# A two-part, four-layer transformer in split fp32 on one core: bunches of VectorE work at MLA, GLA and GQA split or moved to ScalarE, narrow weight tiles converted at their width, opening and embedding block reordered

**Profiler page.** One profiled execution on the slowest core, in us unless ns is written; L12 is line 12 of the kernel. 1 busy time (PEld: TensorE's weight loads), 2 busy tenths in 40 slices (PEclk: granted clock), 3 DMA queues, 4 the chain that ended last, 5 costly groups with the idle time before them and its releaser, 6 DMA issues.

```text
span 1963.1 us, 25017 instructions
## 1 busy us (share of the span) xinstructions
PE 1902.7 (97%) x9121; PEld 1550.2 (79%) x9121; DVE 1251.3 (64%) x2091; ACT 987.7 (50%) x1510; POOL 127.9 (7%) x52
## 2 busy tenths in 40 slices
PE   7999999999999999999999999999989999999997
PEld 6787888888787888887777887888777778878885
DVE  6756673547756673557568667665675686676656
ACT  5445554444445654444643656454546346564544
POOL 0000018200000018200000000000000000000000
PEclk9999999999999999999999999999989999999999
DMA  7544555556544565654634455646444444555562
GB/s 226 161 118 130 171 186 179 182 183 186 166 119 129 182 191 174 183 183 136 191 111 122 130 160 161 200 143 223 147 132 150 125 128 129 169 173 174 177 202 93
DMA packets 167500, 315.33 MB, mean 161 GB/s; under 512 B 12282, under 2 KB 20172, under 8 KB 167252
## 3 DMA queue, kind: packets, MB, share of 16 engines
q1 hardware_dynamic: 166784, 312.01, 51.9%
q10 hardware_dynamic: 596, 1.73, 0.2%
HBM read 312.65 MB, written 1.05 MB: 160 GB/s over the span
## 4 chain that ended last, share of the span: by engine, by line
PE 85%; DVE 8%; ACT 4%; issue 2%; DMA 1%; ACTq 0%; DVEq 0%
PE acc L563 73%; PE mix L530 4%; DVE lo L1437 2%; PE mix L623 2%; ACT hi L1035 1%; PE mix L844 1%; PE mix L611 1%; PE mix L592 1%; PE mix L832 1%; PE mix L813 1%; DVE x L1537 0%; PE mix L800 0%; DVE proj L1623 0%; PE mix L772 0%; ACT junk L1110 0%
## 5 line engine op out<-in xcount | busy, mean ns | idle before, releaser
L1035 ACT ACTIVATE hi<-raw 128x1024 fp32r<-128x1024 f32 x600 | 633.6, 1060 | 566.5 <-PE acc L563 525.6
L1437 DVE TENSOR_TENSOR lo<-raw,hi 128x1024 fp32r<-128x1024 f32 x552 | 666.4, 1226 | 218.5 <-ACT hi L1035 201.1
L563 PE MATMUL acc<-hi,xTh 128*128 128x512 f32 (+3 forms) x1760 | 698.4, 397 | 23.3 <-DVE lo L1437 11.4
L563 PE MATMUL acc<-hi,xTl 128*128 128x512 f32 (+3 forms) x1760 | 681.2, 387 | 0.0
L563 PE MATMUL acc<-lo,xTh 128*128 128x512 f32 (+3 forms) x1760 | 680.7, 387 | 0.0
L563 PEld LDWEIGHTS acc<-hi,xTh 128*128 128x128 f32 x1760 | 335.3, 191 | 104.3 <-issue 36.0
L563 PEld LDWEIGHTS acc<-hi,xTl 128*128 128x128 f32 x1760 | 335.4, 191 | 67.2
L563 PEld LDWEIGHTS acc<-lo,xTh 128*128 128x128 f32 x1760 | 336.1, 191 | 60.1
L563 PE MATMUL acc<-hi,hTh 128*128 128x512 f32 x432 | 172.0, 398 | 0.0
L1007 POOL TENSOR_TENSOR lo<-raw,hi 128x1024 fp32r<-128x1024 f32 x48 | 127.7, 2688 | 672.1 <-ACT hi L1035 672.1
L563 PE MATMUL acc<-hi,hTl 128*128 128x512 f32 x432 | 171.2, 396 | 0.0
(11 more groups left out here) (224 smaller groups left out, 1603.5 us busy)
## 6 DMA issues: line engine op xcount, KB each, us to landing
raw<-in_w_in SPq DMA_DIRECT2D x200, 512.0 KB, 3.7
raw<-in_w_ffn_in SPq DMA_DIRECT2D x80, 512.0 KB, 4.2
raw<-in_w_mlp_up SPq DMA_DIRECT2D x64, 512.0 KB, 3.8
raw<-in_w_mlp_down SPq DMA_DIRECT2D x64, 512.0 KB, 4.6
raw<-in_w_ffn_out SPq DMA_DIRECT2D x44, 512.0 KB, 4.3
raw<-in_w_out SPq DMA_DIRECT2D x32, 512.0 KB, 4.2
raw<-in_w_o_gla SPq DMA_DIRECT2D x16, 512.0 KB, 3.7
raw<-in_w_o_attn SPq DMA_DIRECT2D x16, 512.0 KB, 3.8
```

What stands on the lines that cost most here:

```text
L563: last = nc.tensor.matmul(out, a[:, t * P:(t + 1) * P], w[:, slot, part, 0:c.n], start=(k == 0 and a is ah and w is L.hi), stop=(k == c.k_ ...
L1035: nc.scalar.activation(L.hi[:, slot], L.raw[:, slot], ACT.Copy).then_inc(*n.up("hi_ready"))
L1437: v.tensor_tensor(L.lo[:, slot], L.raw[:, slot], L.hi[:, slot].bitcast(F32), ALU.subtract).then_inc(*n.up("low_by_dve"))
```

**Timings so far.**

| | before |
|---|---|
| median of 3 runs | 1964.87 us (1963.5 to 1965.52) |
| the profiled execution's own time | 1965.03 us |
| span of the profiled execution | 1963.1 us |
| TensorE busy | 1902.7 us (97%) |
| VectorE busy | 1251.3 us (64%) |
| ScalarE busy | 987.7 us (50%) |
| mean granted clock of TensorE | 0.988 |

**Task.**

```python
for l in range(2):                                     # first kind
    p = rms_norm(x, attn_norm[l]) @ w_in[l]            # split into cq, ckv, k_rope, q/k/v of the others, gates
    q  = rms_norm(cq, mla_q_norm[l]) @ mla_w_q_up[l]   # 8 heads of 64 + 32 (the 32 turned by rope)
    kv = rms_norm(ckv, mla_kv_norm[l]) @ mla_w_kv_up[l]# 8 heads of 64 keys + 64 values
    x = x + merge(mla(q, kv, k_rope), moba(...), retention(...)) @ w_out[l]
    x = x + square(relu(rms_norm(x, mlp_norm[l]) @ w_mlp_up[l])) @ w_mlp_down[l]
h = rms_norm(x, final_norm)
for i in range(2):                                     # second kind
    p = rms_norm(h, g_mix_pre[i]) @ w_in_2[i]          # GLA q, k, v, gate; two decay ranks of 16; GQA q, k, v; gates
    o_gla = rms_norm(gla(...), g_gla_out[i]) * silu(gg)
    q = axial_rope(rms_norm(aq, g_q_norm[i])); k = axial_rope(rms_norm(ak, g_k_norm[i]))   # 8 and 2 heads of 128
    mixed = sigmoid(ga) * (o_gla @ w_o_gla[i]) + sigmoid(gb) * (gqa(q, k, v) @ w_o_attn[i])
    h = h + rms_norm(mixed @ w_out_2[i], g_mix_post[i])
    gate, up = split(rms_norm(h, g_ffn_pre[i]) @ w_ffn_in[i])
    h = h + rms_norm((silu(gate) * up) @ w_ffn_out[i], g_ffn_post[i])
    h = h + rms_norm(sigmoid(h @ w_ple_gate[i]) * (p_2[i] @ w_ple_proj[i]), g_ple_post[i])
return h
```

**Change tried.**

- Opening: x comes in three pieces instead of two, the gain of the first norm is loaded and turned alone, the other gains and constants are loaded by SyncE later and turned at unit 6; ScalarE loads its table on a dummy before the first tile.
- `hi` and `lo` are made at the unit's own width and number of row blocks.
- MLA: the chunks of `mla_w_q_up` and `mla_w_kv_up` are drained by ScalarE instead of VectorE; the turns begin a unit earlier, in two releases.
- Second kind of layer: the rotation tables (`make_turns`) are built in two halves beside GLA; the two key heads' squares and scaling go from VectorE to ScalarE.
- Embedding block: the product of embedding and gain is no longer made ahead; the gated rows are multiplied by the gain where they are needed. Squares, gates and the split of the next layer's first rows change order.

```diff
+    def part(self, ring, u):
+
+        c = self.unit[u][0]
+        return ring[:, u % RING, 0:min(2, c.k_tiles), 0:c.n]
...
-MLA_START, BEHIND_TURNS = 21, 1
+MLA_START, BEHIND_TURNS = 20, 1
...
+        if ln == 0:
+            s.to(6)
+            pe.wait_ge(L.sems["gain_rows_loaded"], 16 * (len(GAIN_ROWS) - 1))
+            turn_gains(1, N_GAIN_ROWS)
...
-    pe.wait_ge(L.sems["gain_rows_loaded"], 16 * len(GAIN_ROWS))
-    fill(("gain_cols",), lambda b: [nc.tensor.transpose(L.mix[:, b, 0:N_GAIN_ROWS], L.gain_rows[0:N_GAIN_ROWS, :], L.ident[0:N_GAIN_ROWS, 0:N_GAIN_ROWS])])
+    pe.wait_ge(L.sems["attn_gain_loaded"], 16)
+    turn_gains(0, GAIN_ROWS[0][2])
     s = Stream(L.plan, unit, [(TURN, hidden_turn)])
     pe.wait_ge(L.sems["x0_loaded"], 16)
-    turn_half("x", 0, x_tile)
-    pe.wait_ge(L.sems["x1_loaded"], 16)
+    turn(("x", 0), x_tile, (0, 1))
+    pe.wait_ge(L.sems["x0_rest_loaded"], 16)
+    turn(("x", 1), x_tile, (2, 3))
...
-    for g in range(2):
-        c = slice(g * COLS, (g + 1) * COLS)
-        sp.dma_start(L.x[:, :, c], io["x"][0].rearrange("(t p) d -> p t d", p=P)[:, :, c]).then_inc(L.sems[f"x{g}_loaded"], 16)
-        s.to(1 + g)
+    for c, sem, units in ((slice(0, 256), "x0_loaded", 1), (slice(256, COLS), "x0_rest_loaded", 2), (slice(COLS, D), "x1_loaded", 4)):
+        sp.dma_start(L.x[:, :, c], io["x"][0].rearrange("(t p) d -> p t d", p=P)[:, :, c]).then_inc(L.sems[sem], 16)
+        s.to(units)
+    for name, row, rows in GAIN_ROWS[1:]:
+        sp.dma_start(L.gain_rows[row:row + rows, :], gain_source(io, name)).then_inc(L.sems["gain_rows_loaded"], 16)
+    sp.dma_start(L.const[:, P:CONST_COLS[0]], io["const_first"][:, P:]).then_inc(L.sems["const_loaded"], 16)
...
-        nc.scalar.activation(L.hi[:, slot], L.raw[:, slot], ACT.Copy).then_inc(*n.up("hi_ready"))
+        nc.scalar.activation(L.plan.part(L.hi, u), L.plan.part(L.raw, u), ACT.Copy).then_inc(*n.up("hi_ready"))
...
+        elif c.name == "q_up":
+            act.wait_ge(*n.at("unit_used", c.final + 1))
+            for t in range(NT):
+                last = nc.scalar.activation(L.y[:, t, c.to:c.to + c.n], pair(c)[:, t, 0:c.n], ACT.Identity, scale=L.small[:, LATENT + t:LATENT + t + 1])
+            last.then_inc(*n.up(f"pair{c.pair}_drained"))
+        elif c.name == "kv_up":
+            act.wait_ge(*n.at("unit_used", c.final + 1))
+            for rows, cols in ((L.km[:, :, :, 0:NOPE], slice(0, NOPE)), (L.vm, slice(NOPE, NOPE + MLA_V))):
+                for t in range(NT):
+                    src = pair(c)[:, t].rearrange("p (h d) -> p h d", h=4)[:, :, cols]
+                    last = nc.scalar.activation(rows[:, t, c.to:c.to + 4, :], src, ACT.Identity, scale=L.small[:, LATENT + NT + t:LATENT + NT + t + 1])
             last.then_inc(*n.up(f"pair{c.pair}_drained"))
         elif c.name == "silu":
...
+        keys = [(VAR + 2 * h + t, ROOT + 2 * h + t, L.proj[:, t, at2(AQ) + h * A_D:at2(AQ) + (h + 1) * A_D])
+                for t in range(NT) for h in range(AQ_H, AQ_H + AKV_H)]
         for h in range(GLA_H):
             s.on(2)
+            if h == GLA_H - 1:
+                c = L.plan.chunk(ln, "p", at2(AK))
+                act.wait_ge(*n.at(f"pair{c.pair}_drained", c.turn + 1))
+                for var, _, r in keys:
+                    square(r, var, A_D)
             b = filled(("gla", "o", h))
             for t in range(NT):
                 square(L.mix[:, b, t * GLA_V:(t + 1) * GLA_V], VAR_G + 2 * h + t, GLA_V)
             empty(("gla", "o", h), L.y[:, :, h * GLA_V:(h + 1) * GLA_V], 2 * GLA_V)
             s.on(1)
+        s.to(43)
+        act.wait_ge(*n.next("key_roots"))
+        for _, inv, r in keys:
+            nc.scalar.activation(r, r, ACT.Identity, scale=L.small[:, inv:inv + 1]).then_inc(*n.up("keys_scaled"))
         s.to(46)
         for j in range(4):
             empty(("gqa", "q", j), L.qT[:, 2 * j:2 * j + 2, :], 2 * TOK)
...
@@ -1377,30 +1425,34 @@
         gated(a, 0)
         gated_square(a, 0)
         gated(b, 0)
+        gated_square(b, 0)
         s.to(158)
-        gated_square(b, 0)
         gated(a, 1)
         s.to(159)
-        gated_square(a, 1)
-        gated(b, 1)
         if ln + 1 < BLOCKS:
+            gated(b, 1)
             ln += 1
             split_rows("x", 0, x_gain(ln))
             ln -= 1
+            gated_square(a, 1)
+        else:
+            gated_square(a, 1)
+            gated(b, 1)
         gated_square(b, 1)
         s.to(160)
...
-    act.dma_start(L.const[:, P:CONST_COLS[0]], io["const_first"][:, P:]).then_inc(L.sems["const_loaded"], 16)
-    act.wait_ge(L.sems["ring_clear"], 1)
+    name, row, rows = GAIN_ROWS[0]
+    act.dma_start(L.gain_rows[row:row + rows, :], gain_source(io, name)).then_inc(L.sems["attn_gain_loaded"], 16)
+    act.wait_ge(L.sems["junk_clear"], 1)
+    nc.scalar.activation(L.small[:, UNREAD:UNREAD + 1], L.junk[:, 0:1], ACT.Copy).then_inc(*n.up("table_loaded"))
+    act.wait_ge(*n.next("table_loaded"))
+    act.wait_ge(L.sems["gain_cols_ready"], 1)
+    split("x", 0, gain=x_gain(0))
     high(0)
-    act.wait_ge(L.sems["gain_cols_ready"], 1)
-    split_half("x", 0, x_gain(0))
+    split("x", 1, gain=x_gain(0))
     high(1)
...
-            v.tensor_tensor(L.lo[:, slot], L.raw[:, slot], L.hi[:, slot].bitcast(F32), ALU.subtract).then_inc(*n.up("low_by_dve"))
+            raw, hi, lo = (L.plan.part(a, u) for a in (L.raw, L.hi, L.lo))
+            v.tensor_tensor(lo, raw, hi.bitcast(F32), ALU.subtract).then_inc(*n.up("low_by_dve"))
...
-        link(v.tensor_tensor(y[:, t, cols], L.ple_gate[:, t, cols], L.embed_gain[:, t, cols], ALU.mult))
+        dve.wait_ge(*n.at("ple_rows", in_ple_rows[c, t]))
+        link(v.scalar_tensor_tensor(out=y[:, t, cols], in0=L.gated[:, t, cols], scalar=1 / PLE_ROOT, in1=L.gains[:, 2, cols], op0=ALU.mult, op1=ALU.mult))
...
-        elif c.name == "q_up":
-            drained(scaled(lambda t: y[:, t, c.to:c.to + c.n], c, LATENT), c)
-        elif c.name == "kv_up":
-            heads = lambda a: a.rearrange("p (h d) -> p h d", h=4)
-            scaled(lambda t: L.km[:, t, c.to:c.to + 4, 0:NOPE], c, LATENT + NT, lambda a: heads(a)[:, :, 0:NOPE])
-            drained(scaled(lambda t: L.vm[:, t, c.to:c.to + 4, :], c, LATENT + NT, lambda a: heads(a)[:, :, NOPE:]), c)
...
-        s.to(18)
+        s.to(17)
+        q = L.plan.chunk(ln, "q_up", COLS)
+        dve.wait_ge(*n.at(f"pair{q.pair}_drained", q.turn + 1))
         rope_heads(y[:, :, 0:MLA_H * QK_D].rearrange("p t (h d) -> p t h d", d=QK_D)[:, :, :, NOPE:], MLA_H, ROPE // 2, "mla")
-        s.to(20)
         tell("rows_ready")
         s.to(MLA_START)
+        kv = L.plan.chunk(ln, "kv_up", 4)
+        dve.wait_ge(*n.at(f"pair{kv.pair}_drained", kv.turn + 1))
+        tell("rows_ready")
         for j in range(4):
...
-    def make_turns():
...
+    def make_turns(kind):
...
+        dve.wait_ge(*n.next("squared", NT * GLA_H - 2 + 2 * AKV_H))
+        keys = col(VAR + 2 * AQ_H, 2 * AKV_H)
+        link(v.tensor_scalar(keys, keys, NORM_EPS, None, ALU.add))
...
-
-    def scale_keys():
-
-        link(v.tensor_scalar(col(Q_SCALE, 2 * AQ_H), col(ROOT, 2 * AQ_H), A_D ** -0.5, None, ALU.mult))
-        for h in range(AQ_H, AQ_H + AKV_H):
-            for t in range(NT):
-                r = proj[:, t, at2(AQ) + h * A_D:at2(AQ) + (h + 1) * A_D]
-                last = v.tensor_scalar(r, r, col(ROOT + 2 * h + t), None, ALU.mult)
-        link(last)
+        tell("key_roots")
...
-            s.to(1)
             a, b = (c for c in L.plan.chunks if c.ln == ln - 1 and c.name == "ple")
+            gated_with_gain(a, 1)
             dve.wait_ge(*n.next("squared", 2))
             mean_of_rows(1)
             inverse_root_of_rows(1)
-            gated_with_gain(a, 1)
             add_normed(1, 0)
             s.to(2)
             split_rows("x", 1, x_gain(ln))
             gated_with_gain(b, 1)
+            tell("gain2_free")
...
-        dve.wait_ge(*n.dma("params_loaded", 2 * LAYERS + 2 * (ln - LAYERS + 1)))
-        if ln == LAYERS:
-            dve.wait_ge(L.sems["const_loaded"], 32)
-        make_turns()
...
                 head_squares(2 * h - 2, 2 * h + 2)
             s.on(1)
+            if h == 0:
+                dve.wait_ge(*n.dma("params_loaded", 2 * LAYERS + 2 * (ln - LAYERS + 1)))
+                make_turns(0)
             if h >= 2:
                 head_rope(4 * h - 8, 4 * h - 4, 0)
             s.on(1)
+            if h == 0:
+                make_turns(1)
             if h >= 2:
                 head_rope(4 * h - 8, 4 * h - 4, 1)
             s.on(1)
-        head_squares(8, 10)
-        s.on(1)
         head_roots()
         s.on(1)
-        scale_keys()
-        head_rope(8, 10, 0)
-        s.on(1)
-        head_rope(8, 10, 1)
+        link(v.tensor_scalar(col(Q_SCALE, 2 * AQ_H), col(ROOT, 2 * AQ_H), A_D ** -0.5, None, ALU.mult))
+        for t in range(NT):
+            dve.wait_ge(*n.next("keys_scaled", AKV_H))
+            head_rope(8, 10, t)
```

(106 more changed lines are left out.)

**Estimate beforehand.** The prediction took TensorE to bound the kernel, so only its waits and slow clock could be won back. Its terms summed to 29 us; it took 25 off, giving 1940 us, range 1927 to 1955.

**After the run.** Faster: a run takes 1.7% less time than it did.

The changed kernel takes 1931.21 us (median of 4 runs, 1927.93 to 1937.18) against 1965.19 us for the kernel before in the same series (1963.5 to 1967.2): 34 us less. The ratio is 0.983, with a 95% interval of 0.9804 to 0.9856. The forecast was 1940 us, with a range of 1927 to 1955. The profiled execution of the changed kernel was its fastest: 1927.93 us, with a span of 1925.8 us, 37.3 us under the span before.

The account below looks back on a forecast made before the run.

Parts of the forecast that it names:

- MLA: Both MLA stages: value-write waits of 3.9 us, idle time and slow clock mostly go with work on ScalarE; 6 us.
- Opening: Kernel start: with one gain, the identity and a quarter of x needed, and the table loaded ahead, 4 us gained.
- Start of the second kind of layer: Twice: converting 32-column units at their width and building rotation tables later gives back 8 us over both.
- GQA: Twice, 4.9 us of waits: keys squared and scaled on ScalarE shorten VectorE's chain, with added hand-overs; 3 us.
- Embedding block: Between layers, dropping gain passes and moving the split ahead of a square gives 6 us; same relief at the end, 2 us.
- The 4 us taken off: Whole kernel: some waits will move to the next dependency, so 25 us is taken off instead of the 29 us sum.
- The fear on the slower side: ScalarE's new work delays its weight conversions; each MLA and GQA waits 3 us more with clock dips: 1970 us; slower 0.03.

**Why the prediction was right in its direction and 9 us short in its size.**

- **The main cause.** TensorE no longer waits for bunches of VectorE work at MLA, at GQA and in the embedding block, nor runs at half clock behind those waits. With one of them put back alone, the kernel's trace loses again 7.6 us (MLA; 1938.8 us in all), 7.7 us (the key heads of GQA; 1941.7 us, one run) and 9.6 us (embedding block; 1941.0 us), against 1931.2 us for the whole change. That is 25 of the 34 us, if the three are taken as additive, which was not run. Where a part stayed as changed, its stages took the same time within 0.4 us in every run, but for 1.6 us of slow clock between the layers in the run with the key heads put back. Read forward, from the kernel before to the changed one, the same three places gained 6.1, 5.9 and 10.9 us. The earlier first product (12.38 to 9.16 us) is another 3.2 us in the profiled execution; the opening was not put back.
- **MLA, forecast 6 us for moving the drains to ScalarE:** the two layers gained 3.8 and 2.3 us. The waits of 1.95 us went from both; the first also had slow clock behind it. ScalarE had the room: it was busy 3.81 of the 10 us around the first wait, VectorE 5.50.
- **Opening, forecast 4 us for loading one gain and a quarter of x first:** 3.2 us at the first product and 3.8 us when MLA begins in the profiled execution; 2.4 to 3.2 us when MLA begins in six runs with another part undone. The mechanism held, and the size was up to 1.6 us too large: the wait of 9.2 us stood ahead of the turn of the gains, not of the first product, and the first product now waits 1.9 us for the low part of its weight tile.
- **Start of the second kind of layer, forecast 8 us: this step failed.** It said that VectorE fell behind because a 32-column unit was converted at full width, and that with narrow conversion and later rotation tables the 2.0 us of waits and the slow clock of the stretch (0.90) would go, in both such layers. It had three things wrong. First, with full width put back TensorE waited 0.0 us there, and with the rotation tables put back 0.78 us; what made the 2.0 us is open. Second, it took the second layer to be like the first. There the kernel before waited only 0.35 us, the change gave 0.25 us (14.44 to 14.19), and the clock stayed at 0.76. Third, it booked the slow clock as a consequence of the wait. In all eight traces and in both layers the clock falls while TensorE does the 48 products of 32 columns, in the kernel before ahead of the long wait and in the changed kernel without any; in the first layer the same code took 12.57 us in one execution and 15.84 in another, by the clock alone. So the 3.1 us that the profiled execution shows here (15.67 to 12.57) can't be put down to the change. A little earlier in the first layer the change did gain 1.5 us, in every run, where TensorE's waits fell from 1.7 to 0.4 us; an edit there, the rescaling of x's rows moved from unit 5 to unit 10, may be the cause, but it was not undone.
- **GQA, forecast 3 us for the keys' squares and scaling on ScalarE:** gained 2.2 and 3.7 us. The mechanism was right. The hand-over brought a new wait on a low part of only 0.9 us in each layer, while the old one of 2.5 us went whole, in the second layer with the slow clock behind it.
- **Embedding block, forecast 6 us between the layers and 2 us at the end:** gained 7.9 us, and 2.3 us with 0.7 us in the tail. With the two gain passes alone put back, 2.3 us returned in each block; with the old order of squares, gates and split put back as well, a further 4.3 us between the layers and 0.7 us in the tail. Both mechanisms held; the forecast was 1.9 us short between the layers and 1 us at the end.
- **The 4 us taken off** for waits that move to the next dependency were too many: the new waits are 0.9 us in each of two layers and 0.8 us more ahead of the first product (1.9 for 1.1), and they are already in the gains at GQA and in the opening. Without that discount the sum, 29 us, stands 5 us from the measured 34. That it stands so near is in part luck: what the failed step lacked of its 8 us was made up by GQA and the embedding block, 2.9 us each above their forecast, and by slow clock that went in GLA, which no step had named.
- **The fear on the slower side**, that ScalarE's new work delays its weight conversions, did not come true: TensorE's waits on the high part are 0.4 us in all after the change, from 1.3 us.
- **A part of the profile's gain is no gain of the change.** The profiled execution was the fastest of four. In a GLA stretch of the first layer it has 1.5 us, and in one of the second layer 1.6 us, that differ from the kernel before by the clock alone: the first is slow again in all six runs with a part put back (15.8 us, as before, instead of 14.3), the second in three, with the same wait of 0.3 us ahead of it in each trace. A further GLA stretch of the first layer gained 1.7 us in every run: its slow clock, which stood behind a wait of 0.32 us in the kernel before, is gone with that wait. Which part of the change did this, no run shows. The profiled execution's 12.57 us at the 32-column units are also 1.6 us under the fastest of the six (14.19 us).

**What to carry to other kernels.**

Where one engine is busy 97% of the time, price a change from that engine's own waits, one by one and each layer from its own rows, and then ask what runs on the waited-for engine in the microseconds before. A bunch of short operations there, or a pass that could be done later, was worth about its wait here when it moved off (2.3 us for a wait of 1.95 in the second MLA, 2.2 us for one of 2.5 in the first GQA), and more where slow clock had followed the wait. Align two traces product by product; it separates stages that gain from those that only drift. Do not book slow clock as a consequence of the wait next to it before you have looked which of the two came first, and a second trace shows them together.

**What the runs showed of the hardware that was not expected.**

**The granted clock differed between executions of the same code.** The stretch of the 32-column units had a clock of 0.86 in the changed kernel (12.57 us) and 0.68 with the embedding block, which runs later, put back (15.84 us), with no wait in either. The clock fell from its upper to its lower level at the 46th of the 48 narrow products in one and at the 24th in the other. Four runs of the changed kernel had spans of 1925.8, 1929.6, 1929.1 and 1935.1 us at mean clocks of 0.995, 0.995, 0.993 and 0.991. The Trainium skill, "TensorE: Matmul & The Clock Gate", Part 1 (the HAM clock gate), says that the number of slow matmuls at a kernel's start varies from run to run with the phase of the gate. The traces agree: the first 8 to 15 weight products ran at half clock in the eight of them. The stretch above shows such a difference in the middle of a kernel, too.

**Slow clock ahead of a wait cost nothing here.** Between the layers TensorE does 12 products and then waits for a row of x. In the changed kernel the first seven of them ran wholly or partly at half clock (0.63 us instead of 0.39), and the wait behind them was hidden; with the key heads put back they ran at full clock and TensorE waited. Products of the changed kernel, then of the other one, with the idle time in brackets:

```profile
1402.00 0.77 PE L569 MATMUL acc<-hi,xTh 128*128 128x512 f32 x1 [2.67 <-DVE xTl L1539]
1402.56 0.63 PE L569 MATMUL acc<-lo,xTh 128*128 128x512 f32 x1
...
1406.39 0.66 PE L591 MATMUL mix<-const,x 128*128 128x128 f32 x4
...
1407.74 0.47 PE L569 MATMUL acc<-hi,xTh 128*128 128x512 f32 x1 [0.69 <-DVE lo L1490]
```

```profile
1409.23 0.47 PE L567 MATMUL acc<-hi,xTh 128*128 128x512 f32 x1 [2.67 <-DVE xTl L1526]
1409.54 0.40 PE L567 MATMUL acc<-lo,xTh 128*128 128x512 f32 x1
...
1413.62 0.66 PE L589 MATMUL mix<-const,x 128*128 128x128 f32 x4 [1.39 <-DVE x L1577]
1414.97 0.68 PE L567 MATMUL acc<-hi,xTh 128*128 128x512 f32 x1 [0.69 <-DVE lo L1477]
```

Both take 5.74 us from the first product to the last shown. In the second the half clock came after the wait (0.68 us for the last product shown, 0.63 for those behind it) and cost 1.6 us there. So in this pair of traces idle time and slow clock could not simply be added up, as the prediction did.
